# Weights laid out as they are loaded, and the first unit of an own-token product freed half-way

## What was changed

On the host every weight is rearranged so that what one load brings lies in DRAM as the 128 partitions take it: for layer A rows of 8 KB (v, z, out), 4 KB (q, k) and 512 B (low rank), for layer B one array `b_parts` of 44 x 128 x 4096 numbers, 16 KB a partition. Loads have the same sizes, order and places. In the pairs of units in `OF_PAIRS` (Q0, Q1, Q2, K2, Z, V2) the first unit now holds row blocks 0 to 3 of both column halves and the second row blocks 4 to 7. `own_product` waits for the second unit only at k = 4, and raises `half_read` after k = 3; the load that takes the first unit's place waits for that instead of the product's end.

```diff
+OF_PAIRS = (U_Q0, U_Q1, U_Q2, U_K2, U_Z, U_V2)
+PAIR_ORDER = [LAST_READER[u] for n in OF_PAIRS for u in (n, n + 2)]
...
+def rows_first(w):
+    k, c = w.shape[0] // P, w.shape[1]
+    return w.reshape(k, P, c).transpose(1, 0, 2)
...
+        if n in OF_PAIRS:
+            w = s if n in (U_K2, U_V2) else b
+            col = DI * {U_Q0: 0, U_Q1: 1, U_Q2: 2, U_Z: GROUPS, U_K2: 2, U_V2: GROUPS + 2}[n] + 512 * (i // 2)
+            ks = slice(KHALF * (i % 2), KHALF * (i % 2 + 1))
+            t = np.stack([w[:, ks, c:c + 512] for c in (col, col + DI // 2)], 2)
...
-                sp.dma_start(unit_view(raw[slot], unit), unit[0]).then_inc(raw_full[slot], 16)
+                sp.dma_start(raw[slot][:, 0:unit[1] * unit[2]], unit[0]).then_inc(raw_full[slot], 16)
...
-                    sp.wait_ge(g_full, G_USES.nth(LAST_READER[units_before(u)[-1]]))
-                sp.dma_start(slot_view(u), big_unit(u)).then_inc(w_in[PLACE[u]], 16)
+                    old = units_before(u)[-1]
+                    if first_of_pair(old):
+                        sp.wait_ge(half_read, PAIR_ORDER.index(LAST_READER[old]) + 1)
+                    else:
+                        sp.wait_ge(g_full, G_USES.nth(LAST_READER[old]))
+                sp.dma_start(ring[PLACE[u]], b_parts[u]).then_inc(w_in[PLACE[u]], 16)
...
-                o, w = g_bank(name), [landed(u), landed(u + 1)]
+                o = g_bank(name)
                 for k in range(KC):
+                    if k % KHALF == 0:
+                        pe.wait_ge(w_in[PLACE[u + k // KHALF]], landings(u + k // KHALF))
+                        w = pair_view(u + k // KHALF)
                     for half in range(2):
-                        ins = nc.tensor.matmul(o[half_rows(half), :], lhs[:, k, 0:OWN], w[half][:, k, :], start=k == 0, stop=k == KC - 1)
+                        ins = nc.tensor.matmul(o[half_rows(half), :], lhs[:, k, 0:OWN], w[:, k % KHALF, half, :],
+                                               start=k == 0, stop=k == KC - 1)
+                    if k == KHALF - 1:
+                        ins.then_inc(half_read, 1)
```

More of the change, by code:

```diff
@@ L232, in staged, with parts_of_layer_a, parts_of_layer_b, trunk @@
     return n % 2, STAGED[n - 2][1:] if n >= 2 else None
-def trunk(nc, x, a_w_in, w_gate_up, a_w_out, wk0, w_kv, b_w_in, b_w_out, gains, final_norm, consts, core_consts, out):
+def rows_first(w):
+    k, c = w.shape[0] // P, w.shape[1]
+    return w.reshape(k, P, c).transpose(1, 0, 2)
+def parts_of_layer_a(w_in, w_out):
+    import numpy as np
+    w, o = rows_first(w_in), rows_first(w_out)
+    qk = np.stack([w[:, :, c:c + P] for c in range(0, DM, P)]).reshape(2 * GH, P, KC * P)
+    vz = np.stack([w[:, KHALF * u:KHALF * (u + 1), c:c + DV] for c in range(DM, LRCOL, DV) for u in range(2)])
+    lr = w[:, :, LRCOL:LRCOL + RANK].reshape(P, KC * RANK)
+    return qk, vz.reshape(4 * GH, P, UE), lr, np.stack([o[:, 2 * i:2 * i + 2, :] for i in range(2 * GH)]).reshape(2 * GH, P, UE)
+def parts_of_layer_b(w_in, w_kv, w_out):
+    import numpy as np
+    b, s, o, e = (rows_first(w) for w in (w_in, w_kv, w_out, np.ascontiguousarray(w_kv[:, 0:DI].T)))
+    parts = []
+    for u in range(UNITS):
+        n, i = u - u % 4, u % 4
+        pair_col = 512 * (i // 2) + (DI // 2) * (i % 2)
+        if n in OF_PAIRS:
[3 more added lines that the diff above has]
+            t = np.stack([w[:, ks, c:c + 512] for c in (col, col + DI // 2)], 2)
+        elif n == U_WK:
+            t = e[:, :, 256 * i:256 * (i + 1)]
+        elif n == U_OUT:
+            h = (0, HH, 4, HH + 4)[i]
+            t = o[:, h:h + 4, :]
+        else:
+            col = DI * {U_K1: 1, U_V0: GROUPS, U_V1: GROUPS + 1}[n]
+            col += 512 * i if n in (U_K1, U_V1) else pair_col
+            t = s[:, :, col:col + 512]
+        parts.append(t.reshape(P, 2 * UE))
+    return np.stack(parts)
+def trunk(nc, x, a_qk, a_vz, a_lr, w_gate_up, a_out, b_parts, gains, final_norm, consts, core_consts, out):
     ctx = ExitStack()
@@ L383, in trunk @@
         g_full, g_fa, g_fd = sem("g_full"), sem("g_fa"), sem("g_fd")
+        half_read = sem("half_read")
         t_full, t_fa, t_fd = sem("t_full"), sem("t_fa"), sem("t_fd")
@@ L392, in trunk, with half_unit @@
             sem(n) for n in ("x2_done", "ss_done", "root", "xf_done", "y_done", "out_done"))
[L394 to L402, removed]
+        def half_unit(i, u):
+            return (a_vz[2 * i + u], KHALF, DV, G_A + KHALF * u)
         def qk_a(h, i):
-            return (w_a[:, :, h * P + i * GH * P:h * P + i * GH * P + P], KC, P, G_A)
+            return (a_qk[h + GH * i], KC, P, G_A)
         def out_unit(h, u):
-            return (o_a[:, 4 * h + 2 * u:4 * h + 2 * u + 2, :], 2, DM, G_OUT + 2 * u)
+            return (a_out[2 * h + u], 2, DM, G_OUT + 2 * u)
         def v_a(h, u):
-            return half_unit(VCOL + h * DV, u)
+            return half_unit(h, u)
         def head_units(h, last):
-            units = [v_a(h, 0), v_a(h, 1), half_unit(ZCOL + h * DV, 0), half_unit(ZCOL + h * DV, 1)]
+            units = [v_a(h, 0), v_a(h, 1), half_unit(GH + h, 0), half_unit(GH + h, 1)]
             units += [out_unit(h - 1, 1)] if last else [qk_a(h + 1, 0), qk_a(h + 1, 1)]
@@ L427, in turns, with pair_view, first_of_pair @@
                 body(h, Span(after(B_HEAD, HEAD, h), SHORT if h == GH - 2 else HEAD))
[L430 to L443, removed]
         def low_view(u):
             return ring_lo[PLACE[u]].rearrange("p (k c) -> p k c", k=KC)
+        def pair_view(u):
+            return ring[PLACE[u]].rearrange("p (k f c) -> p k f c", k=KHALF, f=2)
+        def first_of_pair(u):
+            return u % 2 == 0 and u - u % 4 in OF_PAIRS
         def slot_view(u):
@@ L494, in _ @@
                     sp.dma_start(gain[:, :], gains).then_inc(lr_in, 16)
-                    sp.dma_start(raw_lr[:, :, :], w_a[:, :, LRCOL:LRCOL + RANK]).then_inc(lr_in, 16)
+                    sp.dma_start(arena[:, 9536:9664], a_lr).then_inc(lr_in, 16)
             c = Span(B_PRO, PRO)
@@ L1877 @@
     from concourse.bass_utils import run_bass_kernel_spmd
+    a_qk, a_vz, a_lr, a_out = parts_of_layer_a(np.asarray(a_w_in[0]), np.asarray(a_w_out[0]))
     shared = {n: np.ascontiguousarray(v) for n, v in dict(
-        x=x[0], a_w_in=a_w_in[0], w_gate_up=np.concatenate([a_w_gate_up[0], a_b_gate[0:1]], 0), a_w_out=a_w_out[0],
-        wk0=np.asarray(w_kv)[:, 0:DI].T, w_kv=w_kv, b_w_in=b_w_in[0], b_w_out=b_w_out[0],
+        x=x[0], a_qk=a_qk, a_vz=a_vz, a_lr=a_lr, w_gate_up=np.concatenate([a_w_gate_up[0], a_b_gate[0:1]], 0), a_out=a_out,
+        b_parts=parts_of_layer_b(np.asarray(b_w_in[0]), np.asarray(w_kv), np.asarray(b_w_out[0])),
         gains=np.concatenate([np.asarray(g).reshape(-1, P).T for g in (a_norm[0], kv_norm, b_norm[0], a_g_out[0])], 1),
```

## The program it belongs to

```python
# layer A: gated linear attention, 4 heads
proj = rmsnorm(x, a_norm) @ a_w_in                 # (512,1024) @ (1024,5136): q, k, v, z, low rank
x = x + (scan(q, k, v, decay) * silu(z)) @ a_w_out # (512,2048) @ (2048,1024)
# shared keys and values, once
kv = rmsnorm(x, kv_norm) @ w_kv                    # (1024, 12288): K and V of 3 groups, 16 heads of 128
# layer B: queries of 3 groups and a gate, windows of 128, 512, 2048 with dilations 1, 4, 16
proj = rmsnorm(x, b_norm) @ b_w_in                 # (1024, 8192): q0, q1, q2, z
o = softmax-weighted sum over the 3 groups of attention(q_g, k_g, v_g)
x = x + (o * silu(z)) @ b_w_out                    # (2048, 1024)
return rmsnorm(x, final_norm)
```

## The kernel as it stood

| | us |
|---|---|
| median of 3 runs | 742.6 (738.0 to 795.0) |
| the profiled execution, slowest core (core 0) | 746.6 |
| the eight cores of it | 720.7 to 746.6 |
| TensorE busy with matmuls, core 0 | 688.1 |
| VectorE, ScalarE busy, core 0 | 357.5, 261.3 |
| loaded from DRAM, each core | 125.7 MB |

### Profiler output for the unedited kernel

One profiled execution on the slowest core, in us unless ns is written; L12 is line 12 of the kernel. 1 busy time (PEld: TensorE's weight loads), 2 busy tenths in 40 slices (PEclk: granted clock), 3 DMA queues, 4 the chain that ended last, 5 costly groups with the idle time before them and its releaser, 6 DMA issues.

```text
span 746.6 us, 9021 instructions; the slowest of 8 cores (720.7 to 746.6 us)
## 1 busy us (share of the span) xinstructions
PE 688.1 (92%) x3586; PEld 499.6 (67%) x3586; DVE 357.5 (48%) x817; ACT 261.3 (35%) x486; POOL 45.9 (6%) x62
## 2 busy tenths in 40 slices
PE   4899999999999999999999489995959999999785
PEld 3688888888888888888886245552417736569561
DVE  3777277672776737855685221221125348522001
ACT  5555353253532535442424223332134424322000
POOL 0041001310013100320000000000000000000000
PEclk9999999999999999999999889998858878888989
DMA  7331143311333113331399989999998999855592
GB/s 212 114 111 31 28 145 130 112 29 30 119 107 113 30 28 119 108 113 57 79 215 250 273 242 279 232 272 275 277 314 235 283 283 309 288 161 183 153 341 98
DMA packets 69372, 126.54 MB, mean 170 GB/s; under 512 B 2609, under 2 KB 19121, under 8 KB 69330
## 3 DMA queue, kind: packets, MB, share of 16 engines
q1 hardware_dynamic: 69330, 125.97, 56.3%
HBM read 125.70 MB, written 0.26 MB: 169 GB/s over the span
## 4 chain that ended last, share of the span: by engine, by line
PE 77%; DMA 19%; ACT 1%; DVE 1%; issue 1%; SPq 0%; ACTq 0%; DVEq 0%
PE PJ L1359 44%; PE PJ L1588 9%; PE AT L1359 8%; DMA arena<-in_b_w_in 8%; DMA wstore<-in_w_kv 5%; DMA arena_f<-in_b_w_in 4%; PE AT L1472 3%; PE PJ L1596 2%; DMA arena<-in_b_w_out 2%; PE PJ L1649 2%; PE PJ L1807 1%; PE AT L1495 1%; DMA x<-in_x 1%; PE AT L1416 1%; PE PJ L1657 1%
## 5 line engine op out<-in xcount | busy, mean ns | idle before, releaser
L1359 PE MATMUL PJ<-wstore_r,hT_hi 128*128 128x512 f32 x512 | 159.9, 393 | 0.0
L1359 PEld LDWEIGHTS PJ<-wstore_r,hT_hi 128*128 128x128 f32 x512 | 94.6, 188 | 19.0
L567 ACT ACTIVATE wstore_r<-wstore,gain 128x128 fp32r<-128x128 f32 (+2 forms) x144 | 78.0, 618 | 68.6 <-PE PJ L1359 68.6
L1359 PE MATMUL PJ<-wstore_r,hT_lo 128*128 128x512 f32 x256 | 99.9, 390 | 0.0
L1359 PE MATMUL PJ<-wstore_r,arena_r 128*128 128x512 f32 x400 | 97.2, 397 | 0.0
L878 DVE SCALAR_TENSOR_TENSOR wstore_r<-wstore,gain,wstore_r 128x128 fp32r<-128x128 f32 (+2 forms) x144 | 87.8, 669 | 16.4 <-ACT wstore_r L567 16.3
L1588 PE MATMUL PJ<-arena,arena_f 128*64 128x512 f32 x208 | 87.0, 678 | 4.4 <-DMA wstore<-in_w_kv 4.4
L1588 PE MATMUL PJ<-wstore,arena_f 128*64 128x512 f32 x144 | 79.2, 705 | 10.1 <-DMA arena<-in_b_w_in 10.1
L1359 PEld LDWEIGHTS PJ<-wstore_r,arena_r 128*128 128x128 f32 x400 | 75.7, 190 | 17.6 <-DVE x L967 0.2
L1359 PEld LDWEIGHTS PJ<-wstore_r,hT_lo 128*128 128x128 f32 x256 | 48.0, 188 | 10.3
L967 DVE TENSOR_TENSOR x<-PJ,x 128x512 f32<-128x512 f32 x64 | 42.8, 687 | 23.6 <-PE PJ L1359 23.3
(11 more groups left out here) (232 smaller groups left out, 996.3 us busy)
## 6 DMA issues: line engine op xcount, KB each, us to landing
arena<-in_w_kv SPq DMA_DIRECT2D x11, 2048.0 KB, 22.4
wstore<-in_w_kv SPq DMA_DIRECT2D x9, 2048.0 KB, 25.3
wstore<-in_a_w_in SPq DMA_DIRECT2D x16, 1024.0 KB, 6.4
arena<-in_b_w_in SPq DMA_DIRECT2D x8, 2048.0 KB, 28.6
wstore<-in_b_w_in SPq DMA_DIRECT2D x6, 2048.0 KB, 25.2
wstore<-in_a_w_out SPq DMA_DIRECT2D x8, 1024.0 KB, 6.0
arena<-in_b_w_out SPq DMA_DIRECT2D x3, 2048.0 KB, 21.7
wstore<-in_a_w_in SPq DMA_DIRECT2D x8, 512.0 KB, 4.6
```

What stands on the lines that cost most here:

```text
L567: ins = nc.scalar.activation(dst[:, j, :], src[:, j, :], ACT.Copy, scale=gain[:, unit[3] + j:unit[3] + j + 1])
L1359: ins = nc.tensor.matmul(out_ap, stat_[a], mov[b], start=start and i == 0, stop=stop and i == 2)
```

## Forecast, written ahead of the run

Layer B was taken as TensorE's work plus stops set by the load rate. Removing 32.2 us of stops and 9.5 of slow starts, plus a shorter tail, gave 700.3 against 746.6 profiled; from the median 742.6, 697 us, range 682 to 727.

## Timing with the edit

Faster: a run takes 7.2% less time than it did.

The changed kernel takes 685.75 us (685.5 to 686.4), 0.9285 of the kernel before (95% interval 0.9227 to 0.9343). Forecast were 697 us, a range of 682 to 727, and a chance of 0.82 for faster. The ratios here leave out slow runs, in which the cores of a die show a lower clock and the time is some per cent longer (the 795.0 us of the kernel before is one), so they do not follow from its median of 742.6.

What follows compares the result with a forecast made beforehand.

Steps and rivals of the forecast that it cites:

- Bound and direction: Layer B: TensorE's work plus six stops set by the loading rate of 44 units; chance of faster 0.82.
- Rate: Layer B loads: 16 KB adjoining rows arrive at 325 GB/s, 6.45 us a unit, between bounds of 240 and 350.
- The margin of 2.5 us: At unit K1.0 of w_kv: copy ready at 516 us, TensorE there at 518.5, so that stop goes.
- The clock: Layer B up to 696.7 us: five slow starts of 1.9 us go with the stops, 9.5 us in all.
- slow starts: After each TensorE stop the granted clock is low, so a stop costs 1.9 us more than it lasts.
- rival E: Busy TensorE held at low clock from 430 us: 718; if no core shows it, 685. Chance 0.09 (about 714).
- Tail: Five units behind V2's second product, DMA-bound: OUT.3 lands 31.8 us after that product's end, before 38.3.
- Half release: Freeing a pair's first place at half product: 0 under a full queue, 3.5 us in the tail.
- Rival C: Layout brings nothing, rates stay 250 to 290 GB/s; only the half release's 5.5 us, 741. Chance 0.12.
- B: Layer B loads reach only 285 GB/s, 7.36 us a unit; the stop at 606 stays, 724. Chance 0.22.
- D: Rows starting a power of two apart collide in memory, 240 GB/s, 763: slower. Chance 0.05.
- Layer A: No gain from its new rows: TensorE never waits on weights there and DMA engines are a third busy.

Runs made afterwards that it cites:

- the first set: Runs on one chip, against the kernel before: layout alone 0.9462, half release alone on old layout 0.9733, 2 KB runs near 0.9527, 16 KB runs 32 KB apart 0.943.

## Review

### Why the prediction was right, and where it was off

*Bound and direction: right.* Layer B was TensorE's work plus stops set by the rate of loads; the stops went and the time with them.

*Rate: near, and with some luck.* 325 GB/s was taken from w_out's pair; 341 was measured, alike on all cores. K1.0's split began at 510.3 us, forecast for 512, but by two errors that cancel: 18 units at 341 GB/s from 394.1 us would be through at 504.8, and the start took 5.5 us more, where 3 were put in. As forecast, nothing between the first load and the tail made TensorE wait any longer. The margin of 2.5 us that the sum gave at K1.0 was real and thinner: its copy was ready at 514.6 and TensorE came at 516.3, 1.7 us later; at 315 GB/s the stop came back with 5.9 us. At the Trainium skill's share of about 358 GB/s ("HBM Reference", section "Specifications (TRN2)") the measured rate stands at 95%. One count in the text is wrong without harm: behind K1.0 come 15 units up to V2.3, not 11, 97 us at 6.45 and not 71, still less than TensorE's own work.

*The clock: the term that was mis-sized.* The sum took 9.5 us for slow starts and kept core 0's low clock for the rest. V2's second product then ends at 655.0 us; it ended at 635.6. Up to the transposes inside k2p1 the sum was near (518.5, measured 516.3). Behind them core 0 of the kernel before takes 141.7 us, less 1.5 of stop and two slow starts 136.4, and the changed kernel 119.3. That the 17 us between are clock, a core of the first trace that was never held at 0.81 shows (core 5: start, length, what):

```profile
543.77 1.11 PE AT L1606 x4
...
666.52 7.02 PE PJ L1588 x32
```

129.8 us, less 6.1 of stops and two slow starts 119.9: the time of the changed kernel. Core 0 was at 0.81 for most of that stretch (0.79 in the third window of the earlier trace rows), core 1 too, the other six cores never. The text had it as an aside to rival E (685 if no core shows it), with no chance of its own. The layout-only kernel on two chips, and the kernel before on the third, which has no such stretch, show that it comes with the chip or its state and not with the program: such a run says nothing of the kernel. It could have been seen ahead by the view of the cores: 0.931 and 0.941 as the mean clock of cores 0 and 1, 0.958 to 0.973 of the others. The slowest of those, core 2, spans 736.9 us, and a sum on it would have started there.

*Tail.* Forecast 31.8 us from the product's end to OUT.3's landing, measured 33.5; the ending 14.4 for 13.5. So 700.3 - 19.4 + 1.7 + 0.9 = 683.5, the profiled span.

*Half release: right.* 3.5 us forecast, 3.2 measured beside the layout alone. The 0 to 6 us expected of it on the old layout failed, as the kernel for it also changed the form of the loads, and that gave some 15 us; against the kernel with the same loads it stands at 3.5 us, within noise. Rival C's 5.5 us "if the layout brings nothing" were never put to the test.

*Rivals.* B's step, that full engines of two cores can't do better than 285 GB/s, is refuted: 341 at a share of 1.00. A share of 0.96 went with 280 GB/s before and a share of 1.00 with 341 now: it is no measure of the bytes that can come. D, collisions of rows a power of two apart, is refuted for 16 KB rows 16 and 32 KB apart (342 and 345 GB/s). E's harmful half did not come on either chip where the changed kernel was profiled: with TensorE and the DMA engines full from 405 to 615 us (339 GB/s at a share of 1.00) the clock stayed at 1.00. On the chip of the first set every kernel profiled had stretches at 0.81 (33 to 121 us on a core). What brings them on there is not settled, only that the same program has none on another chip.

*Layer A: not tested apart.* Its last product ends at 405.2 us in core 7 of the changed kernel and at 404.1 in core 0 of the kernel before. A run with layer A's old layout was not made.

### What to carry to other kernels

A DMA share of 0.9 is no proof that bytes can't come faster: look at the rate beside it, and compare stretches that load from differently shaped arrays. Lay weights out as the load takes them before tuning its order, and then ask which place falls free last, as waiting moves there. Take the sum for a change from a core or an execution whose clock is undisturbed: look at the clock of every core first.

### What the runs showed that was not expected

The same program, layout alone, ran at a granted clock of 0.81 for 46 to 91 us on each core of one chip and for none on another, about 700 against 688.8 us. Bringing the pairs' units in loads of 1 MB, four runs a partition, from the same old arrays raised the rate from 250 to 283 GB/s and made the kernel 2.0% faster (0.980, 0.972 to 0.988) with every wait at the same point of the product as before. With 16 KB runs all eight cores load at 340 to 345 GB/s (430 to 490 us), within 2% of each other, where the old layout had spread them over 244 to 261; 2 KB runs near one another are as even (312 to 317).
